# Two of a head's four low value parts move from VectorE to GpSimd

**Profile.** How to read it: one execution, slowest core, us unless ns; L and a number is a source line. 1 busy time by engine, 2 the same in 40 slices (tenths; PEclk the granted TensorE clock), 3 DMA queues, 4 the chain that set the end, 5 groups by cost and what they waited for, 6 DMA issues and landing times. The chain is left out here.

```text
span 2986.2 us, 56647 instructions
## 1 busy us (share of the span) xinstructions
PE 2522.7 (84%) x24222; PEld 2139.4 (72%) x24222; DVE 1640.5 (55%) x2556; ACT 920.5 (31%) x1487; POOL 766.2 (26%) x737
## 2 busy tenths in 40 slices
PE   6899898995998983676777999999579999996887
PEld 2577676675877872456566888888479999996765
DVE  3037787554455644785385566566545566564233
ACT  2113243231232333563203333333243334340311
POOL 1111111116766541111313222222022222221421
PEclk8899898997998986678898999999789999998998
DMA  6612444645333413120462444443534353411621
GB/s 263 235 51 83 134 139 136 175 124 172 104 82 97 135 31 97 38 66 24 171 144 66 155 166 158 158 166 139 206 130 144 119 167 110 156 57 57 213 86 60
DMA packets 338408, 374.18 MB, mean 125 GB/s; under 512 B 111343, under 2 KB 274870, under 8 KB 335598
## 3 DMA queue, kind: packets, MB, share of 16 engines
q1 hardware_dynamic: 337088, 367.19, 38.2%
q10 hardware_dynamic: 1070, 3.37, 0.3%
HBM read 230.60 MB, written 139.82 MB: 124 GB/s over the span
## 5 line engine op out<-in xcount | busy, mean ns | idle before, releaser
L3257 PE MATMUL PS<-V_hi,weights_hi 128*128 128x258 f32 x832 | 238.0, 286 | 12.4 <-DVE H L3474 7.2
L3362 POOL TENSOR_TENSOR weights_lo<-weights,weights_hi 128x1664 fp32r<-128x1664 f32 x32 | 122.2, 3820 | 473.4 <-ACT weights_hi L3316 473.4
L462 PE MATMUL PS<-hT_hi,w_in_hi 128*128 128x512 f32 (+1 forms) x640 | 239.9, 375 | 4.4 <-DVE q_out L3057 4.4
L3258 PE MATMUL PS<-V_lo,weights_hi 128*128 128x258 f32 x832 | 236.8, 285 | 0.0
L464 PE MATMUL PS<-hT_hi,w_in_lo 128*128 128x512 f32 (+1 forms) x640 | 236.4, 369 | 0.0
L463 PE MATMUL PS<-hT_lo,w_in_hi 128*128 128x512 f32 (+1 forms) x640 | 236.4, 369 | 0.0
L462 PE MATMUL PS<-h_hi,w_in_hi 128*128 128x512 f32 (+1 forms) x624 | 231.4, 371 | 5.3 <-PEq L113 5.3
L3259 PE MATMUL PS<-V_hi,weights_lo 128*128 128x258 f32 x832 | 235.8, 283 | 0.0
L463 PE MATMUL PS<-h_lo,w_in_hi 128*128 128x512 f32 (+1 forms) x624 | 227.0, 364 | 5.1 <-issue 5.1
L464 PE MATMUL PS<-h_hi,w_in_lo 128*128 128x512 f32 (+1 forms) x624 | 226.6, 363 | 0.0
L3229 PE MATMUL PS<-Q_hi,K_hi 128*128 128x256 f32 x640 | 184.2, 288 | 40.9 <-DMA K_lo<-kl_d 23.5
(11 more groups left out here) (455 smaller groups left out, 6371.0 us busy)
## 6 DMA issues: line engine op xcount, KB each, us to landing
chunk_in<-in_d SPq DMA_DIRECT2D x40, 512.0 KB, 3.4
w_in<-in_e_w_in_dram SPq DMA_DIRECT2D x30, 512.0 KB, 5.1
xnew<-in_o_w_in_dram SPq DMA_DIRECT2D x30, 512.0 KB, 6.3
in_d<-xnat SPq DMA_DIRECT2D x20, 640.0 KB, 6.0
modw<-in_mod_w_dram SPq DMA_DIRECT2D x12, 1024.0 KB, 9.4
xnat<-in_mod_w_dram SPq DMA_DIRECT2D x8, 1536.0 KB, 7.2
v_d<-xnew SPq DMA_DIRECT2D x16, 640.0 KB, 3.0
kh_d<-k_hi SPq DMA_DIRECT2D x16, 640.0 KB, 2.9
```

Source lines behind the costliest of these rows:

```text
L462: pe.matmul(PS[:, bank + off // 512, 0:n], wh[:, k], hh[:, k, t], start=(k == 0), stop=False)
L3257: pe.matmul(out, wh, VH[:, j, q], start=(j == seen[0]), stop=False)
L3258: pe.matmul(out, wh, VL[:, j, q], start=False, stop=False)
L3362: pool.tensor_tensor(WL[n % 2][:], W[:, n % 2], WH[n % 2][:].bitcast(F32), ALU.subtract).then_inc(s["w_lo"], 1)
```

**Starting point.**

- median of 3 runs: 2994.73 us (2987.57 to 2996.17)
- profiled execution, its own time: 2988.02 us
- its span: 2986.2 us
- TensorE matmuls busy: 2522.7 us (84%)
- VectorE busy: 1640.5 us (55%)
- ScalarE busy: 920.5 us (31%)
- GpSimd busy: 766.2 us (26%)
- low value subtractions, VectorE: 16, median 1483 ns, longest 5079 ns
- TensorE waiting for them: 4 times, 5.2 us in all, longest 1.7 us

**Computes.**

```python
log_d = jnp.where(mask, bcum[..., :, None] - bcum[..., None, :] + ic[..., None, :], -jnp.inf)
...
s = jnp.einsum('bhtd,bhsd->bhts', qc, kc) * dmat
num = jnp.einsum('bhts,bhsv->bhtv', s, vc) + g_inter[..., None] * jnp.einsum('bhvk,bhtk->bhtv', c0, qc)
den = jnp.sum(s, -1) + g_inter * jnp.einsum('bhk,bhtk->bht', n0, qc)
h = num / jnp.maximum(jnp.abs(den), jnp.exp(-m_t))[..., None]
```

**Patch.** Two of a head's four subtractions are issued by GpSimd, after its subtraction for the head's first step; VectorE keeps the first two. Both engines wait for the rounded quarter they need, and both add to the one semaphore that TensorE waits for.

```diff
+            def low_value(eng, h, kt):
+                q = slice(VCOL[kt], VCOL[kt] + P)
+                eng.wait_ge(s["v_hi"], 4 * h + kt + 1)
+                eng.tensor_tensor(VL[:, :, q], vraw[:, kt], VH[:, :, q].bitcast(F32), ALU.subtract).then_inc(s["v_lo"], 1)
+
...
                     pool.tensor_tensor(WL[n % 2][:], W[:, n % 2], WH[n % 2][:].bitcast(F32), ALU.subtract).then_inc(s["w_lo"], 1)
+                    if n % TQ == 0:
+                        for kt in (2, 3):
+                            low_value(pool, n // TQ, kt)
...
                 def low_values(h):
-                    for kt in range(4):
-                        q = slice(VCOL[kt], VCOL[kt] + P)
-                        dve.wait_ge(s["v_hi"], 4 * h + kt + 1)
-                        dve.tensor_tensor(VL[:, :, q], vraw[:, kt], VH[:, :, q].bitcast(F32), ALU.subtract).then_inc(s["v_lo"], 1)
+                    for kt in range(2):
+                        low_value(dve, h, kt)
```

**Effect.** The edit cost 0.51% of the run time.

With the change the kernel takes 3001.87 us against 2987.45 us before (medians of 14 runs each): ratio 1.0051, 95% interval 1.0036 to 1.0066, slower by about 15 us. The profiled execution has a span of 2996.5 us, 10.3 us more than the one before.

What follows compares the result with a forecast made beforehand. The prediction took TensorE to be held by the low parts of the values at each head's start. Lateness over four heads, 3 x 3.0 + 3.2, about 12 us, led to 3006 us, range 2997 to 3012.

Steps and rivals of the forecast that it cites:

- TensorE pays for whatever ends after the four subtractions of before: Second head's start: whatever ends later than 2340.2 us is paid by TensorE, which otherwise has hardly a gap.
- VectorE's freed work: Two subtractions, 2.8 us, taken off VectorE; they lie behind the same wait and buy nothing.
- the two engines don't overlap: VectorE stands for nearly all of GpSimd's time: 6.0 + 2.8 = 8.8 us from 2334.4 at the second head.
- GpSimd's quarter: A 1280-element subtraction costs GpSimd about 3.0 us, between 1024 elements in 2598 ns and 1664 in 3820 ns.
- the lateness at heads 2 to 4: Low parts at the second head end at 2343.2 instead of 2340.2 us, 3.0 us late; counted for three heads.
- The first head: From 2197.9 us, 6.0 + 1.4 us follow, to 2205.3 instead of 2202.1: 3.2 us late.
- I expect no second loss: GpSimd's following weight subtraction also slips, but no more than TensorE does, so nothing is added.
- 12 us forecast from waits alone: Lateness over four heads: 3 x 3.0 + 3.2, about 12 us.

**Why the prediction came close, and where two of its terms were off.**

The main cause of the slowdown (ratio 1.0051, 2987.45 to 3001.87 us): GpSimd's and VectorE's subtractions of two SBUF operands run only one at a time. Moving two of a head's four to GpSimd, where each takes 2.7 us instead of 1.5, lengthens the chain TensorE waits for. With VectorE's two subtractions cut to one column in 128 from the second head on, GpSimd's took 5.42 us instead of 6.63, TensorE's wait at the second head fell from 3.39 to 0.83 us, and the heads' stage, from the first low-value subtraction to the last statistic of the result, from 565.6 to 553.5 us (552.8 before the change).

- The prediction said that TensorE pays for whatever ends after the four subtractions of before. Right: its waits for low values went from 5.2 to 14.2 us, while VectorE's freed work bought nothing; none of TensorE's other waits for VectorE at heads 2 to 4 became shorter.
- It said that the two engines don't overlap, read from one place in the trace before: at the first head four subtractions took 9.28 instead of 5.69 us while a GpSimd subtraction of 4.00 us fell among them. Right, and shown with one and the same number of quarters moved: with only the first quarter on GpSimd, while VectorE collects from PSUM, VectorE's three took 4.28 us, TensorE waited 0.36 us, and the ratio was 0.9996; with only the last, they took 6.81 us, the wait was 2.28 us, and the ratio 1.0033. The Trainium skill, SBUF — State Buffer, "SBUF: two separate sides", says that the shared ports are an exclusive lock for the whole instruction, also for a VectorE instruction with two SBUF inputs against a GpSimd one that reads SBUF. The trace agrees: a ten-element VectorE subtraction stood 2.70 us. The Trainium skill, SBUF — State Buffer, "Who interferes with whom", exempts VectorE instructions with at most one SBUF input outside the two-port modes. The trace agrees: GpSimd's quarter beside VectorE's collecting took 2.72 us, no longer than alone.
- Mis-sized term: the lateness at heads 2 to 4, forecast as 3.0 us each, was 2.2 us (11.66 against 9.45 us from ScalarE's first value quarter to the last low part). GpSimd's quarter was put at 3.0 us, between the means of two other sizes; alone it takes 2.7 us. At 1024 elements the mean of 2598 ns holds instances that were themselves shut out (3.46 us for one that started 0.06 us behind a VectorE instruction of two SBUF operands), and the median is 2397 ns; but by the medians, 2397 and 3786 ns, the quarter would still be put at 2.9 us, and the last 0.2 us stay open. The first head lost 2.4 us, not 3.2: the wait there went from 1.7 to 4.1 us.
- Term put at nothing: "I expect no second loss" was said of GpSimd's following weight subtraction alone. For that it was right, TensorE never waited for it. TensorE's clock, of which the prediction says nothing, was the second loss. The stage grew 12.8 us on 9.0 us of added waits. Of the 3.8 us between them, 3.0 stand behind the 3.4 us waits of the second and the fourth head, where the granted clock of the next 10 us averaged 0.83; behind the 1.2 us waits of before it was 1.00. The other 0.9 us lie at the stage's end, behind a wait of 4.14 us that both kernels have, and are not shown to come from the change. With nothing new on GpSimd and only VectorE's word for the last quarter given later, 7.8 us of added waits lengthened the stage by 12.9 us and the kernel by a ratio of 1.0042 (1.0025 to 1.0058). The Trainium skill, TensorE: Matmul & The Clock Gate, "What's actually happening", says that the throttled state is the default and recent activity releases it, with 1.2 and 2.4 GHz as the two states. The traces agree: after the second head's 3.39 us without work matmuls took 0.42 us for a while instead of 0.28, and once TensorE had worked on, the next 10 us had a clock of 1.00 again. Why the third head's wait, as long as the others, was followed by a clock of 1.00 is open.

That the forecast time of 3006 us came so near 3001.87 us is partly luck. The two errors cancelled: 12 us forecast from waits alone, against 9.0 us of waits and 3.8 us of slower running in the trace. And the forecast was added to 2994.73 us, the median of 3 runs, where 14 runs of the same kernel gave 2987.45 us: as a difference the forecast was about 3 us too small, as a time 4 us too large. Timed over 14 runs the loss was about 15 us; the 2 us between that and the traced stage lie within the interval (0.36 to 0.66%, 11 to 20 us).

**What to carry to other kernels.**

Before work goes from VectorE to GpSimd, look in the trace for a place where both subtract from SBUF at once: an instruction several times its median there (5079 against 1483 ns here) says that the sum counts and not the longer of the two. If some must go, give GpSimd what is ready first, while VectorE reads PSUM; here that turned a loss of 0.3% for the last quarter into none for the first; with the first two moved it was still 0.24%. Price a wait of TensorE by more than its length once it grows to some microseconds: here five of the six waits of 3.1 to 3.4 us at heads 2 to 4 and all three of 7.1 us were followed by a low clock, and 20.6 us of added waits cost 28.5.

**What the runs showed of the hardware.**

- VectorE's and GpSimd's subtractions took strict turns: with two on each side, each but the very first stood for the rest of the other's (2.74 us for the first, 4.01, 3.94 and 3.97 us for the others), and a VectorE subtraction of ten elements took 2.70 us.
- After waits of 0.8, 1.5 and 2.3 us at heads 2 to 4 the clock of the following 10 us stayed at 1.00. After about 3.1 us at the second head, with VectorE's word given later, it was 0.83; after 3.4 us with the change it was 0.83 at two heads and 1.00 at a third. So waits alike to 0.01 us (3.39 and 3.38) did not cost alike; what decides it was not tried.
- A low clock behind the first head's wait cost nothing: with the change the clock averaged 0.91 from 2201.5 to 2220 us, where it was 1.00 before, but TensorE's next wait, for VectorE's weighed scores, fell from 1.89 to 0.16 us, and TensorE came from its first value matmul to the end of its next wait for collecting in 17.6 us instead of 17.8.
- Work that came too late met another of GpSimd's instructions: with 2.5 us more on VectorE, the last subtraction ran into GpSimd's weights and took 4.86 us, and TensorE's wait at the second head became 7.11 us instead of the forecast 3.5.
